# Two token merges of a two-layer backbone written anew, with the next block's first products inside the first of them

### Which function is being tuned?

```python
y = ys[dest] * flat_w[order][:, None].astype(xt.dtype)      # two rows of each token, two weights
out = jax.ops.segment_sum(y, tok, num_segments=N)
xl = xl + gt2 * out[:B_ * L].reshape(B_, L, D)
xc = xc + cgt2 * out[B_ * L:].reshape(B_, C, D)
# layer 1:   rmsnorm(x, g) = x * rsqrt(mean(x*x) + EPS) * g
hl = modulate(rmsnorm(xl, norm_g[i, 0]), sh1, sc1)           # x * (1 + scale) + shift
hc = modulate(rmsnorm(xc, norm_g[i, 0]), csh1, csc1)
# recurrent block:
yl, ul = jnp.split(hl @ w_in + b_in, 2, axis=-1)
uc = hc @ w_in[:, LRU_WIDTH:] + b_in[LRU_WIDTH:]
ul = centred_dwconv(ul, conv_w, conv_b)                      # then gates, scan, gelu, w_o
# end of layer 1:  the same merge for the latent tokens, then
return rmsnorm(xl, final_g)
```

### Which lines change?

- First merge (`combine_first`): three buffers in place of two; no copies of indices and weights; the loops are unrolled.
- Normalization and transposition are one matmul: a tile times a 128x128 diagonal of the rows' reciprocal roots. The gain and shift, turned into columns by 32 small matmuls, go in with ScalarE's copy out of PSUM, eight copies of 128x128 a tile. There is one PSUM area for this, of two banks.
- The first turn's `wu` products are made inside the merge, 256 columns after each second tile. The weights of the first turn, the small vectors (packed by the host into one array) and the constants of the decay are loaded and made there too.
- The semaphores are cleared ahead of the first merge and ahead of the second mixture of experts, not behind the first merge.
- Last merge (`combine_last`): four buffers of the gathered rows, no copies, the first weighting by ScalarE.
- In the attention block: pair 1 and the rows of the next stage are loaded earlier, the bias after the output weights.

```diff
-        def combine(l, nt, tabs, ng, hT):
+        def combine_first(tabs, ng, hT, lru):
...
+                        def diag(n):
+
                             v.wait_ge(sqrt_ok, n + 1)
+                            link(v.reciprocal(rs[:, n:n + 1], rt[:, n:n + 1]))
+                            if n >= 2:
+                                v.wait_ge(tr_ok, n - 1)
+                            v.tensor_scalar(dg[n % 2][:, :], ident[:, :], rs[:, n:n + 1], None, ALU.mult).then_inc(dg_ok, 1)
...
+                        add(0)
+                        for n in range(1, nt):
+                            add(n)
+                            diag(n - 1)
+                            if n == 3:
+                                decay_abs()
+                            if n == 5:
+                                decay_log()
+                        diag(nt - 1)
...
+                        def evac(n):
+
+                            w = 0 if n < NTL else 1
+                            a.wait_ge(tr_ok, n + 1)
+                            a.wait_ge(col_ok, 1)
+                            for k in range(KD):
+                                src, to = AREA[:, k, :], to_cols(n)[:, k]
+                                if n < NTL:
+                                    src = src.rearrange("p (r c) -> p r c", c=TILE_COLS)
+                                ins = a.activation(to, src, ACT.Identity, bias=cols[:, 1, w, k:k + 1], scale=cols[:, 0, w, k:k + 1])
+                            ins.then_inc(ev_ok, 1)
...
+                        def turn(n):
+
+                            t.wait_ge(dg_ok, n + 1)
+                            if n:
+                                t.wait_ge(ev_ok, n)
+                            else:
+                                t.wait_ge(col_ok, 1)
+                            for k in range(KD):
+                                mm = t.matmul(AREA[:, k, :], x2[n % NB][:, k * P:(k + 1) * P], dg[n % 2][:, :], start=True, stop=True)
+                            mm.then_inc(tr_ok, 1)
+
+                        def product(c):
+
+                            t.wait_ge(wu_in, 16)
+                            t.wait_ge(ev_ok, 2 * c + 2)
+                            for o, dst_ in enumerate((SA, SB)):
+                                for k in range(KD):
...
+                                    mm = t.matmul(dst_[:, 2 * c * P:2 * (c + 1) * P], wu[:, k, o * P:(o + 1) * P], x,
+                                                  start=(k == 0), stop=(k == KD - 1))
...
+                        columns()
+                        turn(0)
+                        for n in range(1, nt):
+                            turn(n)
+                            if n % 2 == 0:
+                                product(n // 2 - 1)
+                        product(nt // 2 - 1)
+
+        def combine_last(tabs, ng):
+            dst, w01 = tabs
+            nt, NB = NTL, 4
...
+                        def first(n):
+
+                            b = n % NB
+                            a.wait_ge(y_in[b], 32 * (n // NB) + 32)
+                            a.activation(y0[b][:, :], y0[b][:, :], ACT.Copy, scale=w01[:, 0, n:n + 1]).then_inc(first_ok, 1)
...
-                combine(0, NT, tabs, ng, hT)
                 semaphores_anew()
-                sems_ = ahead_sems(1)
-                recurrent(hT, zT, ng, sems_)
+                with ExitStack() as rec:
+                    lru_ = recurrent_first(rec)
+                    combine_first(tabs, ng, hT, lru_)
+                    sems_ = ahead_sems(1)
+                    recurrent(hT, zT, ng, sems_, lru_)
...
+            semaphores_anew()
             moe(1, NTL, RL1, tabs1, ng)
-            combine(1, NTL, tabs1, ng, None)
+            combine_last(tabs1, ng)
```

More of the change, by code:

```diff
@@ L645, in _ @@
                         load_pair(0, first=True)
[L646 to L650, removed]
+                        load_pair(1)
                         for b in range(2):
@@ L1454, in _ @@
                                 hidden(n)
-        def combine(l, nt, tabs, ng, hT):
-            dst, w01 = tabs[0], tabs[1]
-            last = hT is None
-            with ExitStack() as st:
[L1460 to L1470, removed]
+        NPAR = 13
@@ new lines, in recurrent_first @@
+        def recurrent_first(stack):
+            wu, wy = sbuf(stack, "wu", [P, KD, LBW]), sbuf(stack, "wy", [P, KD, LBW])
+            wg, par = sbuf(stack, "wg", [P, 4, 2, LBW]), sbuf(stack, "lru_par", [P, NPAR, KD])
+            UP = [sbuf(stack, f"up{o}", [P, UPW]) for o in range(2)]
+            loads = tuple(sem(x) for x in ("wu_in", "wy_in", "wg_in", "lru_p"))
+            return (wu, wy, wg, par, UP, [sbuf(stack, x, [P, 2, KD]) for x in ("lz", "ls", "ls2", "lacc", "c1", "nc1")],
+                    loads, tuple(sem(x) for x in ("u_ps", "pads", "lam_abs", "lam_exp", "lru_c", "lru_once")))
@@ new lines, in program, with load_gates, load_in @@
+        CW = 4
+        UPW = N + 2 * (CW - 1)
+        SA, SB = banks(0, 3), banks(3, 3)
+        def load_gates(sp, b, wg, wg_in):
+            wgv = A["lru_w_gate"][0].rearrange("d g b (c p) n -> b p (d g) c n", p=P)
+            for q in range(4):
+                sp.dma_start(wg[:, q, :, :], wgv[bass.ds(b, 1), :, q, :, :].rearrange("o p c n -> (o p) c n")
+                             ).then_inc(wg_in, 16)
+        def load_in(sp, b, half, w, s):
+            wiv = A["lru_w_in"][0].rearrange("(k p) n -> p k n", p=P)
+            sp.dma_start(w[:, :, :], wiv[:, :, bass.ds(half * LW + b * LBW, LBW)]).then_inc(s, 16)
@@ L1474, in _ @@
                     def _(sp):
[L1475 to L1480, removed]
+                        for n in range(nt):
+                            if n >= NB:
+                                sp.wait_ge(x2_ok, n - NB + 1)
+                            sp.dma_start(xt[n % NB][:, :], x1_d[n * P:(n + 1) * P, :]).then_inc(x_in[n % NB], 16)
+                            if n == 1:
+                                load_in(sp, 0, 1, wu, wu_in)
+                                sp.dma_start(flat(par[:, :, :]), A["lru_par"]).then_inc(p_in, 16)
+                            if n == 6:
+                                load_in(sp, 0, 0, wy, wy_in)
+                                load_gates(sp, 0, wg, wg_in)
@@ L1499, in _ @@
                     @block.vector
                     def _(v):
[L1501 to L1511, removed]
-                                                        op0=ALU.mult, op1=ALU.add))
[L1513 to L1520, removed]
@@ L1522, in norm @@
-                        def norm(n, j, w, first=False):
-                            v.wait_ge(sqrt_ok, n + 1)
[L1524 to L1555, removed]
+                        link = Chain(v, dv, 3 * nt, 0)
+                        n_ = [0]
+                        def once(ins):
+                            n_[0] += 1
+                            ins.then_inc(c_once, 1)
+                            v.wait_ge(c_once, n_[0])
@@ L1557, in _, with tile @@
+                        diag(nt - 1)
+                        link.end()
                     @block.scalar
                     def _(a):
-                        def root_(n, j, first=False):
+                        def tile(n):
+                            b = n % NB
                             a.wait_ge(x2_ok, n + 1)
-                            if not first:
+                            to = by_columns(x2_d[0:L, :], n) if n < NTL else x2_d[n * P:(n + 1) * P, :]
+                            a.dma_start(to, x2[b][:, :]).then_inc(x_out[b], 16)
+                            if n:
@@ L1569, in tile @@
-                        def tile(n, j, grid, first=False):
-                            if not last:
-                                a.wait_ge(x2_ok, n + 1)
-                                to = by_columns(x2_d[0:L, :], n) if grid else x2_d[rows(n), :]
-                                a.dma_start(to, x2[j][:, :]).then_inc(x_out[j], 16)
-                            root_(n, j, first)
-                        def store(n, j, rows):
-                            if last:
-                                a.wait_ge(h_ok, n + 1)
-                                a.dma_start(out[0, rows, :], hb[j][:, :]).then_inc(h_out[j], 16)
@@ L1592, in _ @@
-                        rows = lambda n: bass.ds(n * P, P)
-                        tile(0, 0, True, True)
-                        tile(1, 1, True, True)
-                        store(0, 0, slice(0, P))
-                        evac(0, 0, True)
-                        with a.Fori(1, NTL // 2) as i:
-                            for j in range(2):
-                                n = 2 * i + j
-                                tile(n, j, True)
-                                store(n - 1, 1 - j, rows(n - 1))
-                                evac(n - 1, 1 - j, True)
@@ L1603, in _ @@
-                        for n in range(NTL, nt):
-                            tile(n, n % 2, False)
-                            store(n - 1, 1 - n % 2, rows(n - 1))
```

(137 more changed lines are left out.)

227 lines of the change are left out of this document (121 added, 106 removed).

### What does the profiler show before the change?

The page is one execution under the profiler, slowest core; times in us unless marked ns, Lnnn a source line. Parts: engine busy times, 40 slices in busy tenths (PEclk is TensorE's granted clock), DMA queues, the critical chain, the costliest instruction groups (busy, mean ns, idle before and its releaser), DMA issues. The chain is left out here.

```text
span 2989.6 us, 63587 instructions
## 1 busy us (share of the span) xinstructions
PE 2542.9 (85%) x25020; PEld 1660.6 (56%) x25021; DVE 1071.3 (36%) x2270; ACT 884.8 (30%) x1916; POOL 416.4 (14%) x593
## 2 busy tenths in 40 slices
PE   6989999999969959989998179999998688898870
PEld 2567777777735547656665134454445465665540
DVE  4333233333334342212221845557454311111116
ACT  1134344344420003323323214333411132232221
POOL 2110000000021012212211400001010111121113
PEclk8999999999989979999999579999998799999985
DMA  9921111111223298999997730002122999899986
GB/s 343 406 98 44 51 34 60 53 46 51 103 97 97 79 406 359 416 380 410 415 417 294 255 83 29 28 28 70 65 85 88 399 411 417 358 416 416 417 348 232
DMA packets 147790, 658.22 MB, mean 220 GB/s; under 512 B 31664, under 2 KB 46256, under 8 KB 90768
## 3 DMA queue, kind: packets, MB, share of 16 engines
q1 hardware_dynamic: 116256, 555.65, 47.3%
q0 software_dynamic: 16800, 47.40, 4.5%
q10 hardware_dynamic: 14544, 52.45, 4.5%
HBM read 583.51 MB, written 71.93 MB: 219 GB/s over the span
## 5 line engine op out<-in xcount | busy, mean ns | idle before, releaser
L1251 PE MATMUL PS<-wt,xT 128*32 128x256 f32 x11648 | 704.6, 391 | 104.2 <-DMA wt<-in_w 55.6
L1251 PEld LDWEIGHTS PS<-wt,xT 128*32 128x32 f32 x11648 | 446.7, 112 | 332.8 <-issue 100.8
L818 PE MATMUL PS<-hT,slab 128*128 128x256 f32 x1680 | 385.0, 382 | 0.5
L1266 PE MATMUL PS<-wt,hidT 128*32 128x256 f32 x5824 | 361.0, 385 | 11.3 <-ACT y L1184 7.3
L1184 ACT ACTIVATE y<-PS 32x256 f32<-32x256 f32 x736 | 275.7, 375 | 268.0 <-PE PS L1266 260.0
L1434 DVE STREAM_TRANSPOSE xT<-xg 128x256 f32<-128x256 f32 x186 | 82.8, 445 | 732.8 <-PE PS L1251 713.1
L818 PEld LDWEIGHTS PS<-hT,slab 128*128 128x128 f32 x1680 | 312.0, 191 | 45.4 <-issue 4.8
L1266 PEld LDWEIGHTS PS<-wt,hidT 128*32 128x32 f32 x5824 | 228.0, 112 | 109.0 <-issue 13.0
L1178 ACT ACTIVATE th<-PS 128x128 f32<-128x128 f32 x186 | 51.6, 277 | 591.8 <-PE PS L1251 585.7
L1149 POOL DMA_INDIRECT xg<-h_d,ib x192 | 188.8, 983 | 157.0 <-POOL ib L1146 155.9
L753 DVE TENSOR_REDUCE low<-PS 128x1 f32<-128x256 f32 x160 | 66.1, 422 | 390.6 <-PE PS L799 319.4
(11 more groups left out here) (306 smaller groups left out, 2646.1 us busy)
## 6 DMA issues: line engine op xcount, KB each, us to landing
wt<-in_w SPq DMA_DIRECT2D x264, 1024.0 KB, 21.5
wt<-in_w2s SPq DMA_DIRECT2D x132, 1024.0 KB, 23.6
OT<-in_ada_w SPq DMA_DIRECT2D x30, 1024.0 KB, 17.6
ys_d<-y ACTq DMA_DIRECT2D x46, 512.0 KB, 8.5
ys_d<-zero SPq DMA_DIRECT2D x8, 2368.0 KB
aw<-in_ada_w SPq DMA_DIRECT2D x18, 1024.0 KB, 19.8
slab<-in_qkv_s SPq DMA_DIRECT2D x24, 512.0 KB, 3.7
x_d<-x_p ACTq DMA_DIRECT2D x18, 512.0 KB, 3.4
```

What stands on the lines that cost most here:

```text
L818: mm = pe.matmul(W, slab[m][:, k, :], hT[:, k, c * PIECE:(c + 1) * PIECE], start=(k == 0), stop=(k == KD - 1))
L1251: mm = t.matmul(PS[32 * g:32 * g + 32, UP, 0:QD], xT[:, k * 32:k * 32 + 32], wt[b][:, q, c * 1024 + g * QD:c * 1024 + g * QD + QD], start= ...
L1266: mm = t.matmul(PS[32 * g:32 * g + 32, DOWN, 0:QD], hT[:, k * 32:k * 32 + 32], wt[b][:, q, c * 1024 + g * QD:c * 1024 + g * QD + QD], star ...
```

### How fast was the old version?

| | |
|---|---|
| time, median of 3 runs | 2995.3 us (2989.42 to 2997.89) |
| the profiled execution | 2991.32 us, its span 2989.6 us |
| PE (TensorE) busy | 2542.9 us, 85% |
| DVE (VectorE) busy | 1071.3 us, 36% |
| ACT (ScalarE) busy | 884.8 us, 30% |
| mean granted TensorE clock | 0.917 |
| DMA | 658.22 MB, mean 220 GB/s |

### What was expected?

VectorE was taken to bound the first merge before, TensorE and ScalarE in turn after; -30 (first merge) - 9 (last merge) + 2 (semaphores) made about -37 us, forecasting 2958 us, range 2938 to 2983 us.

### Did it help?

Run time stayed within half a per cent, down by 0.2%.

The changed kernel takes 2987.28 us, median of 12 runs (2982.97 to 2992.26); the kernel before, beside it, 2993.48 us, median of 12 (2989.42 to 2997.89). The ratio is 0.998 with a 95% interval of 0.9971 to 0.9988: about 6 us faster, where 37 us were forecast. The profiled execution has a span of 2983.7 us against 2989.6 us, and the mean granted TensorE clock is 0.920 against 0.917.

The account below looks back on a forecast made before the run.

Parts of the forecast that it names:

- the attention block's loads: Attention block: its loads were said not to be on the path; no term for them stood in the sum.
- The first merge was forecast to gain 30 us net: First merge: products end some 40 us earlier, less what the convolutions and gates behind it take; 30 us counted.
- TensorE and ScalarE work in turn: First merge: new bound with one PSUM area; about 65 us for ten tiles against about 80 us before.
- two tiles were put at 13 us: First merge, full clock: two transpositions, one product and one exposed evacuation, 2.2 + 6.2 + 2.2 + 2.3, about 13 us.
- The 6.2 us for a product: First merge: one product of 16 matmuls at the full clock, 6.2 us within the two-tile estimate.
- The convolutions: Behind the first merge: both, about 6.5 us each, make the gates wait some 5 us beyond the `wy` product.
- The merge's last `wu` product: First merge: the products should end near 1740 us of the trace instead of 1781.8 us.
- The last merge was forecast to gain 9 us: Last merge: without copies and first weighting, some 9 us saved, less if the transfers can't follow.
- A tile was put at 5.6 us: Last merge: about 5.6 us a tile left, against 6.7 us each before.
- The further clearing of semaphores: Added semaphore clearing: costs about 2 us.
- The slow way that was named: First merge: TensorE stays at 1.2 GHz, products end 30 us beyond 1781.8 us, kernel about 3010 us; slower given 0.05.

### Why was the prediction wrong?

The main cause of the measured outcome: the change moves one of eight zero-fills, or clears, of the experts' output rows (2368 KB, about 45 us at 53 GB/s on two of the 16 DMA engines) behind the attention block's other loads, and layer 0's output weights wait in the same queue until it is through. TensorE's wait for them grew from 20.3 to 46.2 us, which took back most of what the merges gain. With this one clear put back under the attention block's work the changed kernel took 2940.82 us instead of 2987.28 us; moved alone in the kernel before, it made that 44.4 us slower (3038.45 us); with both merges new and the old load order the time was 2960.59 us.

Step by step:

- The step that failed: the prediction said that the attention block's loads are not on the path, and gave no reason. They were: before the change TensorE already stood 20.3 us in that stage for the output weights. No row of that stage stood in the sum. The new load order, priced at 0, cost 26.7 us. Two parts make it up: the last clear ends 47.7 us later, and some 20 us are given back because the weights no longer wait for four GpSimd passes over the gain and for the bias; at TensorE's first product with the weights 27.4 us are left.
- The first merge was forecast to gain 30 us net and gained 24.5 us (26.3 us up to the first `wy` product of the recurrent block, less 1.8 us behind it). The mechanism was right: TensorE and ScalarE work in turn over one PSUM area, and TensorE comes up to 2.4 GHz with the products. The size was off: two tiles were put at 13 us and took 15.4 us (an evacuation between two transpositions leaves TensorE idle for 3.08 us, a product takes 7.1 us instead of 6.2 us, and transpositions fell back to the low clock behind some waits, 3.65 us instead of 2.0 us). The 6.2 us for a product were too low by the trace before already: there all five products took 37.58 us, 7.5 us each with their start at the low clock. Not counted were 6.3 us at the start for the 32 matmuls that make the columns, and the stop between two tiles at which VectorE makes the decay's constants, for which TensorE waited 3.1 us.
- The convolutions were to stick out behind the merge by some 5 us beyond the `wy` product; they cost 1.8 us, since both ran from 1787.91 to 1801.50 us, nearly all of it under `wy` (1786.27 to 1800.24 us).
- That the net gain came within 5.5 us of its forecast is in part luck. The merge's last `wu` product was to end some 42 us earlier than before, counted from the merge's first load; it ended 27.1 us earlier (110.0 against 137.1 us). The forecast took off 10 to 12 us for what follows, of which it named only the 5 us of the convolutions, and less than 3 us of it came.
- The last merge was forecast to gain 9 us and gained 8.8 us. A tile was put at 5.6 us and took 5.35 us; the seven steps from the first tile to the last gained 11.0 us, and a later first tile, which the forecast did not have, took 2.3 us of it back.
- The further clearing of semaphores was put at 2 us. The gaps in which semaphores are now cleared grew by 0.6 us ahead of the first merge and by 0.9 us ahead of the second mixture of experts.
- The merges together, forecast at -37 us with the semaphores, gave -33.5 us when they were run with the old load order. Without the step on the loads the forecast of 2958 us would have been near: 2960.59 us.
- The slow way that was named, TensorE at 1.2 GHz through the whole merge, did not come about: the granted clock was 0.50 from 1680 to 1700 us, 0.71 in the next 20 us and 1.00 in the 20 us after them. Its price of 3010 us was not the sum of its parts either: 30 us more in the first merge, 9 us less in the last and 2 us for the semaphores make 3018 us.

That a clear runs on two engines follows from a rule of the Trainium skill, "DMA: Bandwidth & Descriptors", section "Why a DMA increments its semaphore by 16 and not by 1": a transfer is spread over the largest number of engines up to 16 that divides the slowest dimension of both its access patterns. For 74 partitions that is 2, for 16 partitions it is 16; the traces agree: the DMA share was 0.13 with 74 partitions and 0.96 when the clears were made to read from 16. The same page of the Trainium skill, section "Queues, rings and completion order", says that an engine takes its descriptors in ring order. By that rule the clears hold up what later transfers of their queue put on the two engines. The trace shows more: when the output weights were issued 56 us earlier, ahead of the program's wait for the clears, all 16 engines together moved only the clears' 53 GB/s until 850 us, and the weights took 61.6 us to land instead of 9.6 us. What held the weights' share on the other fourteen engines is not shown.

Two small rests lie largely within what the same stretch varies by from trace to trace. The first merge began 2.9 us later than the shift ahead of it explains, of which 0.6 us are the semaphores: from the attention block's output products to the merge's first load it was 767.1 us before and 767.8 to 770.0 us in the five traces with the new merges (the changed kernel and four variants of it). And 3.5 us were gained between the first gates and the last merge, though the semaphores cost 0.9 us there: that stretch took 1127.9 us before and 1124.4 to 1127.4 us in the five. Why it became shorter stays open.

### What carries over to other kernels?

Read the trace of the stage in which each piece of a diff acts, the seemingly harmless pieces first: a transfer that nobody needs soon may stand in a queue ahead of one on which an engine waits, and then its whole length counts (here 45 us). A queue's bulk work belongs where the engines are busy with other things, and how many DMA engines a transfer uses should be seen in the DMA share before it is called background. Once the merge's products fill TensorE's idle time, the next gain should be in what makes it wait; no run here tested that. Constants made outside the tile loop are one candidate. A second PSUM area is another, but not a free one here: the products hold six of the eight banks of the program's PSUM tensor and the one area the other two.

### What did the runs show of the hardware?

A transfer of 2368 KB from 74 partitions ran at 53 GB/s on two DMA engines, 26 GB/s each; from 16 partitions it ran at 104 GB/s on all 16, under 7 GB/s each. Eight times the engines gave twice the rate.

While those 16 engines were taken, ScalarE stood 20.50 and 20.76 us for nothing that the profile shows, where it stood 18.6 us in both stops together with the clears on two engines. Both stops lie where ScalarE's loop over two pairs of the attention block starts again. What it waited for isn't recorded. The page of the profile lists instruction transfers among the DMA queues, and the Trainium skill, "Runtime: NRT & Kernel Launch", section "Instruction fetch mechanics", says that engines stream their instructions in blocks by DMA; that a block was held up behind the clears would fit, but is argued, not shown.
